# ScalarE's order before the MLA output projection: round the attention output before the HGRN head outputs are taken, instead of between head 3 and head 4

**Trace summary.** How to read it: one execution, slowest core, us unless ns; L and a number is a source line. 1 busy time by engine, 2 the same in 40 slices (tenths; PEclk the granted TensorE clock), 3 DMA queues, 4 the chain that set the end, 5 groups by cost and what they waited for, 6 DMA issues and landing times.

```text
span 950.0 us, 16843 instructions
## 1 busy us (share of the span) xinstructions
PE 886.3 (93%) x6755; PEld 844.1 (89%) x6755; DVE 519.9 (55%) x1093; ACT 469.9 (49%) x908; POOL 618.1 (65%) x360
## 2 busy tenths in 40 slices
PE   5999999999999997999999979999899799998895
PEld 4886799999998897999999979999788799997794
DVE  3304111389937627654331125879974649799655
ACT  5435666622346535544444444344557554445663
POOL 4622455555556997999998887766843877764060
PEclk9999999999999999999999998999999999998987
DMA  8522634424242445365555672744220626543001
GB/s 261 167 78 89 222 92 131 133 90 134 91 132 89 143 168 178 108 203 183 199 155 161 189 225 58 223 134 145 78 90 11 180 69 201 175 136 133 1 1 45
DMA packets 133773, 125.97 MB, mean 133 GB/s; under 512 B 6432, under 2 KB 131744, under 8 KB 133696
## 3 DMA queue, kind: packets, MB, share of 16 engines
q1 hardware_dynamic: 133216, 124.11, 41.7%
q10 hardware_dynamic: 480, 0.79, 0.3%
HBM read 123.70 MB, written 1.05 MB: 131 GB/s over the span
## 4 chain that ended last, share of the span: by engine, by line
PE 80%; DVE 9%; ACT 4%; POOL 4%; DMA 2%; issue 2%; ACTq 0%; DVEq 0%
PE PS L574 21%; PE PS L576 21%; PE PS L575 20%; PE PS L804 3%; POOL w_lo L1059 3%; PE PS L565 2%; DMA ring<-in_w_in 1%; PE PS L982 1%; PE PS L953 1%; PE PS L925 1%; ACT w_hi L1182 1%; DVE zoneB L1907 1%; PE PS L770 1%; DVE zoneB L1623 1%; DVE PS L1852 1%
## 5 line engine op out<-in xcount | busy, mean ns | idle before, releaser
L1059 POOL TENSOR_TENSOR w_lo<-ring,w_hi 128x1024 fp32r<-128x1024 f32 (+1 forms) x235 | 539.6, 2310 | 254.9 <-ACT w_hi L1182 244.1
L574 PE MATMUL PS<-x_hi,w_hi 128*128 128x256 f32 (+2 forms) x1560 | 461.2, 296 | 23.0 <-POOL x_lo L1069 8.4
L576 PE MATMUL PS<-x_hi,w_lo 128*128 128x256 f32 (+2 forms) x1560 | 448.3, 287 | 0.0
L575 PE MATMUL PS<-x_lo,w_hi 128*128 128x256 f32 (+2 forms) x1560 | 447.3, 287 | 0.0
L574 PEld LDWEIGHTS PS<-x_hi,w_hi 128*128 128x128 f32 (+1 forms) x1560 | 298.5, 191 | 29.3 <-issue 25.7
L575 PEld LDWEIGHTS PS<-x_lo,w_hi 128*128 128x128 f32 (+1 forms) x1560 | 297.9, 191 | 1.4 <-issue 0.2
L576 PEld LDWEIGHTS PS<-x_hi,w_lo 128*128 128x128 f32 (+1 forms) x1560 | 298.0, 191 | 0.0
L1182 ACT ACTIVATE w_hi<-ring 128x1024 fp32r<-128x1024 f32 (+2 forms) x233 | 235.4, 1013 | 83.4 <-PE PS L576 79.5
L1165 ACT ACTIVATE zoneA<-PS 128x272 f32<-128x272 f32 (+4 forms) x80 | 31.6, 396 | 138.5 <-PE PS L576 137.5
L1852 DVE SCALAR_TENSOR_TENSOR PS<-zoneA,cols,PS 128x256 f32<-128x256 f32 x240 | 98.7, 485 | 0.1
L1165 ACT ACTIVATE zoneB<-PS 128x256 f32<-128x256 f32 (+4 forms) x115 | 40.8, 379 | 89.0 <-DVE PS L1819 39.1
(11 more groups left out here) (271 smaller groups left out, 1202.3 us busy)
## 6 DMA issues: line engine op xcount, KB each, us to landing
ring<-in_w_in SPq DMA_DIRECT2D x58, 1024.0 KB, 5.4
ring<-in_w_ffn_in SPq DMA_DIRECT2D x22, 1024.0 KB, 5.1
ring<-in_w_out SPq DMA_DIRECT2D x12, 1024.0 KB, 5.1
ring<-in_w_ffn_out SPq DMA_DIRECT2D x16, 704.0 KB, 4.7
ring<-in_w_mla_o SPq DMA_DIRECT2D x4, 1024.0 KB, 5.2
ring<-in_w_hg_o SPq DMA_DIRECT2D x4, 1024.0 KB, 5.2
ring<-in_w_kv_b SPq DMA_DIRECT2D x2, 1024.0 KB, 5.5
ring<-in_w_q_b SPq DMA_DIRECT2D x2, 768.0 KB, 4.5
```

The costliest lines, as they stand in the source:

```text
L574: mm(out_, hi_w, hi_x, start=start, stop=False)
L575: mm(out_, hi_w, lo_x, start=False, stop=False)
L576: return mm(out_, lo_w, hi_x, start=False, stop=stop)
L1059: sub(lo_w, src, hi_w, ALU.subtract).then_inc(sem("w_lo"), 1)
```

**Starting point.**

| what | value |
|---|---|
| times, three runs | 949.37, 949.4, 951.79 us |
| the profiled execution's own time | 951.79 us, span 950.0 us |
| PE busy | 886.3 us (93%) |
| POOL busy | 618.1 us (65%) |
| ACT busy | 469.9 us (49%) |
| DVE busy | 519.9 us (55%) |
| chain that ended last, by engine | PE 80%, DVE 9%, ACT 4%, POOL 4%, DMA 2%, issue 2% |
| stage 282.0 to 288.5 us | PE busy 6.28 of 6.50 us, granted clock 1.00 |
| stage 288.5 to 295.0 us | PE busy 6.50 of 6.50 us, granted clock 1.00 |
| stage 295.0 to 309.0 us | PE busy 14.00 of 14.00 us, DVE 13.79, POOL 9.70, granted clock 1.00 |
| stage 309.0 to 325.0 us | PE busy 14.46 of 16.00 us, POOL 15.16, granted clock 1.00 |
| stage 325.0 to 344.3 us | PE busy 17.04 of 19.30 us, POOL 19.30, granted clock 1.00 |
| stage 344.3 to 369.0 us | PE busy 24.70 of 24.70 us, granted clock 0.93 |

**Task.**

```python
o = hgrn2_chunk_scan(qh, 1.0 - fgate, split(i), jnp.log(fgate))      # 8 heads of 128
o = rms_norm(o, norm_g) * jax.nn.silu(split(g))
y_a = o.reshape(B, L, HG_WIDTH) @ w_hg_o[l]
y_b = mla_mixer(cq, ckv, kpe, ...) @ w_mla_o[l]
mixed = (gate_a * y_a + gate_b * y_b) @ w_out[l]
```

**Patch.** Only ScalarE's program changes, and only its order. Before, it takes heads 0 to 3 (a square and a copy each), then rounds the eight pieces of the attention output into `x_hi`, then runs a tiny square root (`warm`), which loads that function's table, then goes on with the norms, `mlo` and heads 4 to 7. After, the eight `x_hi` copies and `warm(ACT.Sqrt)` come first, and then all eight heads in one loop, with the two norms and the takes of `mlo` chunks 0 and 1 after head 3 as before. No instruction is added or removed, and the other four engines keep their programs.

```diff
-            def take_head(h):
-
+            for h in range(HEADS):
+                act.wait_ge(sem("mla_o_out"), 2 * h + 2)
+                af(x_hi[:, h, META:L], o_mla[:, h, :], ACT.Copy).then_inc(sem("hi_mla"), 1)
+            warm(ACT.Sqrt)
+            for h in range(HEADS):
                 g = CHUNK["o", h]
                 act.wait_ge(sem("chunk_done"), g + 1)
                 af(o_sq[:, h, :], PS[:, BANK[g], 0:SEQ], ACT.Square).then_inc(sem("sq_hg"), 1)
                 take("o", h, o_h[:, h, :], n=SEQ)
-
-            for h in range(4):
-                take_head(h)
-            for h in range(HEADS):
-                act.wait_ge(sem("mla_o_out"), 2 * h + 2)
-                af(x_hi[:, h, META:L], o_mla[:, h, :], ACT.Copy).then_inc(sem("hi_mla"), 1)
-            warm(ACT.Sqrt)
-            for pair in range(2):
-                std("hg", pair + 1, 2 + pair, eps_rms, PS[:, 2 + pair, :])
-                take(*part("mlo", pair), y_mla[:, pair, :], n=SEQ)
-            for h in range(4, HEADS):
-                take_head(h)
+                if h == 3:
+                    for pair in range(2):
+                        std("hg", pair + 1, 2 + pair, eps_rms, PS[:, 2 + pair, :])
+                        take(*part("mlo", pair), y_mla[:, pair, :], n=SEQ)
                 if h in (5, 7):
                     take(*part("mlo", h // 2), y_mla[:, h // 2, :], n=SEQ)
                     std("hg", h // 2 + 1, 2 + h // 2, eps_rms, PS[:, 2 + h // 2, :])
```

**Predicted.** The prediction took TensorE, fed by ScalarE through two banks, as the limit where the change acts. A 2.8 us later `mlo` start less 0.4 us returned gave 2.4 us, or 951.8 us, range 950.4 to 953.4 us.

**Outcome.** Slower: a run takes 0.53% more time than it did.

The changed kernel took 954.53 us (median of 5 runs, 952.83 to 955.49), the kernel before 949.4 us (948.6 to 951.79). The ratio is 1.0053, with a 95% interval of 1.0038 to 1.0068: about 5 us slower.

What follows compares the result with a forecast made beforehand.

Steps and rivals of the forecast that it cites:

- the clock: TensorE's granted clock after its longer pause before `mlo`: a fall was named as possible, about 1.7 us, outside the sum.
- the delay by order: Heads 0 to 3 up to `mlo`: moved work of 3.95 us makes the first `mlo` matmul 2.8 us later.
- what comes back: At the start of `mlo`: `x_lo` pieces, ready earlier, no longer pace TensorE, returning 0.3 to 0.4 us.
- no slack behind it: From `mlo` up to 344 us: all hangs on `mlo` chunks being taken, so nothing absorbs the shift.
- the strongest way to a clear slowdown: TensorE's longer pause before `mlo` lowers its clock, about 1.7 us, giving 953.5 us; slower by over 0.3% had chance 0.37.

**Why the prediction was wrong.**

Forecast were 951.8 us, a range of 950.4 to 953.4 us, and 0.37 for slower by over 0.3%; measured were 954.53 us against 949.4 us, ratio 1.0053 (1.0038 to 1.0068). The direction was right and the size was half. The step that failed is the clock: its term in the sum was nothing, and it measured 1.66 us.

**The main cause.** ScalarE's eight copies of the attention output (2.55 us) and a table load (1.28 us) were put ahead of the squares and takes of the HGRN heads, and TensorE computes heads through two banks that ScalarE must free. The time from ScalarE's take of the last `hg` chunk to its take of the first `mlo` chunk grew from 11.92 to 16.28 us, by 4.36 us. Of that, 2.70 us is the order itself and 1.66 us is TensorE's clock, which stood at 0.50 for over 3 us behind TensorE's new pause of 3.25 us: with that pause filled by idle matmuls and nothing else changed, the clock stayed at 1.00 and the stretch was 14.62 us. The delay by order reaches the end: with TensorE held up by idle matmuls in the kernel before, so that this stretch grew by 2.90 us at full clock, the whole kernel took 1.0030 times as long (1.0017 to 1.0042), which is 2.85 us (1.6 to 4.0). For the 1.66 us of the clock that is not shown, as said below.

**Right: the delay by order.** The prediction put the square of head 3 at 3.4 us later and the first `mlo` matmul at 2.8 us later. With the pause filled, so that the clock held, head 3 was squared 7.97 us after the last `hg` take where the forecast had 8.0 (3.39 us later than before), and the second `mlo` matmul (the first one's row is blurred by its wait) came 9.61 us after it against 6.69 us before: 2.92 us later. The two halves of the move were measured alone too: with the copies alone ahead the stretch was 1.17 us longer, with the table load alone ahead 0.94 us. They sum to 2.11 us and not 2.70. Most of the rest would be the 0.46 us for which ScalarE used to wait for head 0: each half, moved alone, fills it, and both together fill it only once.

**Slightly off: what comes back.** The forecast gave 0.3 to 0.4 us back because `x_lo`, which GpSimd would now finish early, would no longer pace `mlo`; 0.22 us came back (2.92 us at the start of `mlo`, 2.70 us at its first take). The order thus cost 2.70 us in all where the sum had 2.4 us.

**Right, as far as 370 us: no slack behind it.** From the take of `mlo` chunk 0 to the last `mix` rounding near 370 us, eight traces agree to 0.06 us once they are sorted by the clock of one stage on the way, whatever was lost ahead. Beyond 370 us only the held-up kernel's total speaks, and its 1.6 to 4.0 us can't exclude some slack.

**Wrong: the clock was left out of the sum.** The prediction kept TensorE at full clock through the pause and named the fall only as the strongest way to a clear slowdown, at a price of 1.7 us. The fall happened in both traces of the changed kernel: 0.50 for over 3 us, at a cost of 1.66 us. The price, read from a fall in a later stage, was right; the likelihood was not, and the range ended at 953.4 us, just under the 953.5 us that the prediction itself worked out for this case. The trace of before bore hints of it: behind a wait of 2.0 us for a weight piece it showed 0.86 from 344 to 356 us, and the change made a pause of 3.25 us out of none, which the sum itself implied. The pause that did it stood ahead of head 2. The page "TensorE: Matmul & The Clock Gate" of the Trainium skill says in Part 1, on the HAM clock gate, that the slow clock is the default and activity releases it, with 1.2 and 2.4 GHz as its two levels. By that rule, the traces agree: 0.50 behind an empty pause and 1.00 behind the same pause filled, with heads 0 and 1 squared at the same times after the take (5.20 and 5.73 us empty, 5.19 and 5.72 us filled).

**What stays open.** Order and clock sum to 4.36 us in the stage; the whole kernel lost 5.0 us (3.6 to 6.5) in its first runs and 4.2 us (2.6 to 5.8) when it was run again, so the sum is within both. But filling the pause hardly moved the medians: the ratios were 1.0043 (1.0024 to 1.0062) with float32 matmuls and 1.0041 (1.0027 to 1.0055) with fp32r ones, against 1.0053 and 1.0044 unfilled, where a saving of 1.66 us at the end would make about 1.003. Two pairs of traces, filled against unfilled, say opposite things: the filled kernel's lead near 370 us was 1.68 and 1.65 us, and at the last matmuls it had grown to 2.63 us in one pair and turned into 0.67 us behind in the other. The granted clock over the whole execution went the same way: 0.972 filled against 0.966 unfilled in the first pair, 0.969 against 0.975 in the second. What comes behind 370 us thus moved the end by up to 2.3 us between two traces, more than the 1.66 us that the filling saves. That a fall avoided early is as a rule paid later is not shown, and neither is that the 1.66 us arrive at the end.

**What to carry to other kernels.**

Work that is "ready early" is free only if no one waits for the engine that does it: here ScalarE freed TensorE's banks, and its copies cost 1.17 us and its table load 0.94 us when they stood ahead of that, though the load had been hidden behind matmuls. These are figures of the stage, read at full clock. When a sum of waits makes a new empty pause on TensorE, put the clock into the sum and not beside it: in this kernel a pause of 3.25 us brought half clock in both traces and 1.66 us on top, and pauses of 1.73 and 0.80 us at the same place, in one trace each, did not. Filling such a pause with idle matmuls kept the clock up in the stage, but no gain in the whole time is shown for it. Where totals scatter by more than the effect, as here by several microseconds, measure a stretch between two fixed events in each trace; it repeated to 0.01 us here. What such a stretch gains need not show at the end.

**What the runs showed of the hardware.**

Behind the pause of 3.25 us the clock fell late: it was still 1.00 during the pause and for the first 0.7 us of work behind it (about 1 us in the second trace), and then 0.50 for over 3 us of full work. So the cost fell on matmuls that look busy, and the wait before them looks innocent. Behind another wait, of 2.0 us, the moment varied: in the kernel before, work resumed at 344.30 us and the clock from 344 to 345 us was already 0.63; with the copies alone ahead, work resumed at 345.29 us, and the clock was 1.00 up to 346 us and 0.88 in the microsecond behind it.

The same wait does not always bring the fall. This wait of 2.0 us, for a weight piece, begins near 342 us in the kernel before and near 347 us in the changed one. In four of eight traces the clock from 344 to 356 us was 0.86, in the other four 1.00, and the changed kernel's two traces are one of each. The two groups lie 1.5 us apart at 370 us. The Trainium skill's page "TensorE: Matmul & The Clock Gate" says in Part 1 that the monitor runs freely and does not start with the kernel, so the moment at which it switches varies. Two traces of one kernel that differ would fit that; no run here tests it.

A table load of ScalarE took 1.28 us, and the next instruction began 1.30 us after its start (283.50 and 284.80 us); the tiny root that forces it added 0.11 us. The page "ScalarE: Activation LUTs" of the Trainium skill, under "What ACT_TABLE_LOAD costs", gives 1283 ns for the load, with which the trace agrees, and a further 1380 ns of drain for each switch. No such gap stands before or behind the load in these traces, and with the load alone moved ahead of the heads, head 0 came only 0.97 us later; the measurement decides.
